# An expert loop: where the next expert's rows are transposed and how they are modulated

**Trace summary.** The page is one execution under the profiler, slowest core; times in us unless marked ns, Lnnn a source line. Parts: engine busy times, 40 slices in busy tenths (PEclk is TensorE's granted clock), DMA queues, the critical chain, the costliest instruction groups (busy, mean ns, idle before and its releaser), DMA issues.

```text
span 1888.5 us, 21257 instructions
## 1 busy us (share of the span) xinstructions
PE 1711.5 (91%) x7957; PEld 1189.6 (63%) x7957; DVE 1467.4 (78%) x1563; ACT 1122.4 (59%) x872; POOL 212.1 (11%) x116
## 2 busy tenths in 40 slices
PE   6888889899999929999999999999999999999994
PEld 1268789687888716565565565565565665565663
DVE  3446999974434568888888888888888888888885
ACT  5525445542522426677677677677677677676673
POOL 2001446420000010000001001001011011011010
PEclk9989999999999969999999999999999999999998
DMA  9622120112424377899999999999999999999983
GB/s 390 228 77 73 50 67 28 53 60 67 121 79 156 126 293 278 319 389 333 349 385 345 348 393 336 351 391 336 363 379 340 375 367 335 384 345 324 385 328 118
DMA packets 143066, 494.01 MB, mean 262 GB/s; under 512 B 11249, under 2 KB 23889, under 8 KB 139952
## 3 DMA queue, kind: packets, MB, share of 16 engines
q1 hardware_dynamic: 137680, 477.13, 67.5%
q0 software_dynamic: 3680, 11.14, 2.6%
q10 hardware_dynamic: 1676, 5.35, 0.8%
HBM read 480.28 MB, written 13.21 MB: 261 GB/s over the span
## 4 chain that ended last, share of the span: by engine, by line
PE 71%; DVE 16%; issue 5%; ACT 4%; DMA 3%; SPq 0%; DVEq 0%; POOL 0%; ACTq 0%; another core or an unknown queue 0%; POOLq 0%
PE ps L1708 48%; PE ps L1552 11%; DVE ring L1132 5%; DVE ya L1355 3%; ACT w_hi L919 3%; PE ps L1450 2%; PE ps L1514 2%; DVE ring_lo L1364 2%; PE ps L1614 1%; PE ps L1632 1%; DMA xr<-in_x_sample 1%; DVE ring L1160 1%; PE ps L1692 1%; DVE a_lo L1077 1%; PE ps L1529 1%
## 5 line engine op out<-in xcount | busy, mean ns | idle before, releaser
L1364 DVE TENSOR_TENSOR ring_lo<-ring,w_hi 128x2048 fp32r<-128x2048 f32 x384 | 870.2, 2289 | 127.3 <-ACT w_hi L919 127.3
L919 ACT ACTIVATE w_hi<-ring 128x2048 fp32r<-128x2048 f32 x384 | 729.1, 1915 | 237.2 <-PE ps L1708 237.2
L1708 PE MATMUL ps<-w_hi,xe_hi 128*80 128x512 f32 x1024 | 407.2, 398 | 56.6 <-DVE ring_lo L1364 51.0
L1708 PE MATMUL ps<-ring_lo,xe_hi 128*80 128x512 f32 x1024 | 405.7, 396 | 0.0
L1708 PE MATMUL ps<-w_hi,xe_lo 128*80 128x512 f32 x1024 | 403.1, 394 | 0.0
L1708 PEld LDWEIGHTS ps<-w_hi,xe_hi 128*80 128x80 f32 x1024 | 153.0, 149 | 148.0 <-DVE ring_lo L1364 58.2
L1708 PEld LDWEIGHTS ps<-w_hi,xe_lo 128*80 128x80 f32 x1024 | 153.2, 150 | 85.4 <-issue 3.2
L1708 PEld LDWEIGHTS ps<-ring_lo,xe_hi 128*80 128x80 f32 x1024 | 153.2, 150 | 80.6 <-issue 2.3
L1708 PE MATMUL ps<-w_hi,h_hi 128*80 128x512 f32 x512 | 203.6, 398 | 0.0
L1708 PE MATMUL ps<-ring_lo,h_hi 128*80 128x512 f32 x512 | 201.3, 393 | 0.0
L1708 PE MATMUL ps<-w_hi,h_lo 128*80 128x512 f32 x512 | 201.0, 393 | 0.0
(11 more groups left out here) (242 smaller groups left out, 2230.8 us busy)
## 6 DMA issues: line engine op xcount, KB each, us to landing
ring<-in_w_e SPq DMA_DIRECT2D x192, 2048.0 KB, 9.1
ring<-in_w_mod SPq DMA_DIRECT2D x24, 1024.0 KB, 10.4
ring<-in_w_in SPq DMA_DIRECT2D x12, 1024.0 KB, 5.2
ring<-in_w_in SPq DMA_DIRECT2D x16, 512.0 KB, 3.7
xr<-in_x_sample SPq DMA_DIRECT2D x8, 512.0 KB, 13.8
ring<-in_w_rnn_out SPq DMA_DIRECT2D x8, 512.0 KB, 3.8
ring<-in_w_conv_out SPq DMA_DIRECT2D x8, 512.0 KB, 3.9
ring<-in_w_out SPq DMA_DIRECT2D x8, 512.0 KB, 4.1
```

The costliest lines, as they stand in the source:

```text
L919: eng.activation(w_hi[m % 2][:, 2 * half:2 * half + 2, :], chunk(m)[:, 2 * half:2 * half + 2, :], ACT.Copy).then_inc(unit_hi, 1)
L1364: eng.tensor_tensor(w_lo(m)[:, 2 * half:2 * half + 2, :], w, w_hi[m % 2][:, 2 * half:2 * half + 2, :].bitcast(F32), ALU.subtract)\
L1708: ins = eng.matmul(ps[0:CAP, bank + b, :], x[:, k0 + kk, :], w[:, kk, 512 * b:512 * b + 512], start=first and kk == 0 and n == 0, stop=las ...
```

**Old kernel.**

| what | before |
| --- | --- |
| median of 3 runs | 1890.12 us (1889.15 to 1890.17) |
| span of the profiled execution, first to last instruction | 1888.5 us |
| median less that span | 1.6 us |
| TensorE busy | 1711.5 us (91%) |
| VectorE busy | 1467.4 us (78%) |
| ScalarE busy | 1122.4 us (59%) |
| GpSimd busy | 212.1 us (11%) |
| mean granted clock of TensorE | 0.967 |

**Computes.**

```python
v = rmsnorm(x, norm2_g) * (1 + sc2) + sh2
...
g, idx = lax.top_k(jnp.swapaxes(affin, 1, 2), cap)
xe = jax.vmap(lambda xb, ib: xb[ib])(v, idx)
hdn = jax.nn.silu(jnp.einsum('becd,edf->becf', xe, w_e1)) * jnp.einsum('becd,edf->becf', xe, w_e3)
ye = jnp.einsum('becf,efd->becd', hdn, w_e2) * g[..., None].astype(v.dtype)
```

**Change tried.** It takes the modulation out of `split_xe` and puts it on VectorE between the remainder of the second hidden half and the last chunk of weights. It consists of two operations over all 640 elements of a partition, a product with a table and a sum with a table, in place of sixteen. The tables `xe_scale` and `xe_shift` lie in `ln_sq` and are filled once by four copies on VectorE, behind the sums of the gate rows. On TensorE the transposes of the next rows move from behind product 9 to ahead of it, and go to banks 0 and 1 instead of 6 and 7; they wait for the second Silu, which reads those banks. `hi_xe` on ScalarE keeps its place. VectorE clears its step semaphore once per expert.

```diff
+        xe_scale = flat(ln_sq)[:, 0:KD * CAP].rearrange("p (k c) -> p k c", k=KD)
+        xe_shift = flat(ln_sq)[:, KD * CAP:2 * KD * CAP].rearrange("p (k c) -> p k c", k=KD)
...
                     eng.tensor_tensor(g2b, g2b, bias2, ALU.add).then_inc(rows_ready, 1)
+                    for table, column in ((xe_scale, a2), (xe_shift, modc[:, 24:24 + KD, :])):
+                        for s, lo, hi in ((1, 0, CAP_S), (0, CAP_S, CAP)):
+                            ins = eng.tensor_copy(table[:, :, lo:hi], column[:, :, s:s + 1].broadcast_to([P, KD, hi - lo]))
+                    ins.then_inc(xe_tables, 1)
...
-            def modulate_xe():
-
-                for k in range(KD):
-                    b, c = 6 + k // 4, CAP * (k % 4)
-                    for s, lo, hi in ((1, 0, CAP_S), (0, CAP_S, CAP)):
-                        ins = eng.tensor_scalar(xeT[:, k, lo:hi], ps[:, b, c + lo:c + hi], a2[:, k, s:s + 1],
-                                                modc[:, 24 + k, s:s + 1], ALU.mult, ALU.add)
-                ins.then_inc(xe_modulated, 1)
+            def modulate_xe(n):
+
+                eng.wait_ge(xe_turned, n)
+                half = KD // 2
+                step.did(eng.tensor_tensor(xeT.rearrange("p (b k) c -> p b (k c)", b=2), ps[:, 0:2, 0:half * CAP],
+                                           xe_scale.rearrange("p (b k) c -> p b (k c)", b=2), ALU.mult))
+                step.wait()
+                eng.tensor_tensor(xeT[:, :, :], xeT[:, :, :], xe_shift, ALU.add).then_inc(xe_modulated, 1)
...
             def split_xe(n):
-                eng.wait_ge(xe_turned, n)
-                modulate_xe()
                 eng.wait_ge(xe_hi_ready, n)
...
                     if m == 10:
                         split_h(i, 1)
+                        modulate_xe(i + 2)
                 split_xe(i + 2)
...
                 output(i)
+                step.restart()
 
             split_piece(0, 0)
+            eng.wait_ge(xe_tables, 1)
+            modulate_xe(1)
+            step.restart()
             split_xe(1)
...
-                    ins = eng.transpose(ps[:, 6 + k // 4, CAP * (k % 4):CAP * (k % 4) + CAP], xe[:, P * k:P * k + P],
+                    ins = eng.transpose(ps[:, k // 4, CAP * (k % 4):CAP * (k % 4) + CAP], xe[:, P * k:P * k + P],
                                         ident[0:CAP, 0:CAP])
...
                 turn_h(1)
+                eng.wait_ge(h1_silu, i * 2 + 2)
+                turn_xe(i + 2)
                 hidden_product(9)
                 eng.wait_ge(hT_ready, i * 2 + 2)
-                turn_xe(i + 2)
                 hidden_product(10)
```

More of the change, by code:

```diff
@@ L373, in trunk_layer @@
         unit_used = sem("unit_used")
+        xe_tables = sem("xe_tables")
         xe_modulated = sem("xe_modulated")
```

**Predicted.** Bound: TensorE's pause at each expert boundary, with the modulation ahead of the next weights on VectorE and ScalarE. 15 x 3.58 = 53.7 us, clock stretches 7.3, start 2.1, together 63.1: forecast 1827.0 us, range 1822 to 1840.

**Outcome.** New time over old: 0.9665, so faster.

The changed kernel takes 1827.06 us (median of 4 runs, 1826.75 to 1827.41) against 1889.8 us (4 runs, 1889.15 to 1890.17): a ratio of 0.9665, with a 95% interval from 0.9652 to 0.9679. The profiled execution itself took 1826.75 us around a span of 1824.9 us. Forecast were 1827.0 us and a span of 1825.4 us.

A forecast was written before the change was run, and what follows sets the result against it.

The forecast's parts named there:

- What bounds it: Boundary between experts: modulation ahead of the next weights on VectorE and ScalarE pauses TensorE, costing 3.58 us at each of 15.
- The two operations: Modulation on VectorE: two operations over 128x640 elements take 1.65 us in place of sixteen in 3.72 us.
- The cover: Last chunk's remainder on VectorE is done 1.0 us before product 11 wants it; next expert's first weights have 1.2 us.
- The transposes: TensorE, moved ahead of product 9: same 0.51 us; joining two interruptions gains 0.3 to loses 0.2 us, taken as 0.
- The tables: Four copies once on VectorE behind the gate row additions: 1.5 us, or 3.0, hidden in 3.10 us of idle; cost nothing.
- The weights: DMA stream in the expert loop: 25.7 MB a period take 62.8 us at 410 GB/s, under 68.1; cost nothing.
- The rival's price: Weight stream binds in the expert loop: period 68.8 us, 1837 us, chance 0.06; strong form 1888 us, chance 0.02.
- The falls of the clock: Four low-clock stretches behind pauses at expert boundaries go with the pauses: 7.3 us gained; if they stay, 1834 us.
- The start: First expert's modulation, open in front of the first matmul, gets shorter by 3.73 - 1.65 = 2.1 us, once.
- Late rows: Rival: gathered rows miss the earlier transposes ahead of product 9; slower from about 29 us late, 1987 us at 35; chance 0.02.

The follow-up runs named there:

- the tables alone: Changed kernel with the two table operations in the old place behind the last chunk, transposes in their old place and banks 6 and 7: 1850.47 us.
- the place alone: Changed kernel with the modulation in its new place but as sixteen small operations, transposes moved as in the change: 1844.79 us.
- the kernel with three products: Changed kernel with the table product made three times, each behind a wait for the one before: 1839.66 us.
- the transposes alone: Changed kernel with sixteen small modulation operations in the old place on VectorE; transposes in new place and banks, tables filled but not read: 1935.54 us.
- the transposes with the tables: Changed kernel with the two table operations put back behind the last chunk on VectorE, transposes in their new place: 1880.21 us.

**Why the prediction was right, point by point.**

**What bounds it: right.** The pause was the modulation in front of the next weights on two queues. With the tables alone the pause shrinks by nearly what the modulation shrinks (2.04 of 2.13 us); with the place alone it leaves the boundary.

**The two operations: right.** 1.65 us forecast, 1.59 us measured, from the two nearest rows of the same size.

**The cover: right.** 1.0 us forecast from the rows, 1.06 us by the kernel with three products. The place of the next pause, product 11, was right as well: it is where the sixteen operations and the third product make TensorE wait.

**The transposes: right that they move at no cost, with a part that the prediction didn't state.** They cost TensorE the same 0.51 us (1102.71 to 1103.22), and the two interruptions made one show neither gain nor loss: a period is 68.10 us, as the sum had it. The prediction counted the 0.5 us by which they push the last chunk's rounding as covered; with the modulation in the new place it is, and with it in the old place it isn't, which the transposes alone show (0.55 us more pause). That the cover needs them wasn't said; it is 0.8 us a period.

**The tables: right.** The four copies took until 580.03 us, 0.94 us together, and the next split of weights still stood idle for 2.36 us, where it was 3.10:

```profile
579.09 0.55 DVE L1267 COPY ln_sq<-a 128x512 f32<-128x512 f32 x2
579.56 0.55 DVE L1267 COPY ln_sq<-modc 128x512 f32<-128x512 f32 x2
580.03 0.81 DVE L1253 TENSOR_TENSOR m_lo<-ps,m_hi 128x640 fp32r<-128x640 f32 x1
583.21 1.23 DVE L1085 TENSOR_TENSOR b_lo<-ring,b_hi 128x1024 fp32r<-128x1024 f32 x1 [2.36 <-ACT b_hi L741]
```

**The weights: right that the stream doesn't bind.** The loads land later than before (7.7 to 10.2 us in the earlier trace rows) but in time:

```profile
L549 SPq DMA_DIRECT2D ring<-in_w_e x12: 372/373/373, 1120.3 to 1182.8; - x12
...
DMA to landing us min/median/max: 8.7/10.8/13.2
```

The rival's price was off: the share of 0.96 was read as 68.8 us of work, but the stream can do a period in 64.3. A share near 1.0 thus isn't yet the stream's limit; the rate in a full stretch, 410 GB/s and so 62.8 us, was the better guide.

**The falls of the clock: right for this change, for a reason that is not fully known.** They went with the pauses, 7.3 us. Had about 2 us of the pause stayed, a forecast that counts the pause alone would have been some 20 us too low, as the expectation for the transposes with the tables was.

**The start: right in the term, with luck in the total.** Forecast were 2.1 us. From the modulation's start to the split of the rows it was 710.30 - 705.78 = 4.52 us before and is 708.81 - 706.30 = 2.51 us now, 2.0 us less:

```profile
710.30 0.83 DVE L1372 TENSOR_TENSOR xe_lo<-ya,xe_hi 128x640 fp32r<-128x640 f32 x1 [0.80 <-ACT xe_hi L924]
...
706.30 0.82 DVE L1361 TENSOR_TENSOR ya<-ps,ln_sq 128x640 f32<-128x640 f32 x1 [5.33 <-PE ps L1696]
708.81 0.82 DVE L1377 TENSOR_TENSOR xe_lo<-ya,xe_hi 128x640 fp32r<-128x640 f32 x1 [0.80 <-ACT xe_hi L927]
```

But the rows came 0.45 us later than before, so the first matmul moved from 711.26 to 709.76, 1.5 us. VectorE was already 0.53 us later ahead of the four copies (575.55 against 575.02 us at the split before the gate sums), and kernels with the same code ahead of the loop start it anywhere from 708.91 us (the tables alone) to 710.35 us (transposes with the tables). The loop made up for it: from there to the end of the last product it takes 1801.06 - 709.76 = 1091.3 us against 1864.42 - 711.26 = 1153.2, 61.9 us less where 53.7 + 7.3 = 61.0 were forecast; half a microsecond of the 0.9 more is the first period. The span fell by 63.6 us where 63.1 were forecast; that the medians meet within 0.1 us is in part luck, since terms missed by half a microsecond either way and the runs alone spread over 0.7 us.

**Late rows: rightly held unlikely, but nearer than it looked.** The gather's 7.7 us to landing were taken as fixed. In the changed kernel GpSimd already works longer at its two transfers, 4.94 us for the scatter where it was 2.73, and 2.70 us for the gather where it was 0.94; it lands 9.9 us after 1139.86, and with some 21 us to the next transposes (1102.71 + 68.1 = 1170.8) it doesn't show in the time.

```profile
1126.37 4.94 POOL L632 DMA_INDIRECT acc_dram<-ya,idx_s  x1 [50.47 <-remote]
...
1139.86 2.70 POOL L617 DMA_INDIRECT ya<-xn_dram,idx_g  x1 [0.27 <-POOL idx_g L615]
```

**What to carry to other kernels.**

When an engine pauses once a period, write down the chain behind the last finished work on every queue and look for an item that could have been done before that work: here it was worth about as much as making the item faster (45 us and 40 us alone), and both together just fitted. Count the cover in microseconds before the move, since it decides how fast the moved work has to be. A part of a change can do harm alone and still be what the rest needs; test parts in the company in which they'll run.

**What the runs showed that was not expected.**

TensorE with a third less to do made the kernel slower than the changed one (1874.9 us against 1827.06), because VectorE then had no gap in which GpSimd could prepare a gather: 25.51 us instead of the changed kernel's 2.70. With a faster TensorE, then, what stands next is not one rate alone but a coupling of three engines.

A pause of 1.92 us brought a fall of the granted clock in twelve of fourteen periods, and one of 3.41 us in four. A shorter pause can thus cost more in clock than a longer one: with 1.92 us the falls took back 19 us, with 3.41 us 7.3, in one traced execution each.
